# Hybrid decoder block on eight cores: the convolution's halo in two copies, its shifts on two queues, its gated product behind tile 17

## The diff under test

The halo's low half is copied in two DMAs, each issued by ScalarE right behind the eviction it needs, and added in two parts, the first ahead of the scores of the last head. `u1` is shifted by two DMAs on SyncE's queue and `u2` by two on ScalarE's, the long ones of 127 and 126 rows undivided (six DMAs on one queue before). ScalarE's stand ahead of the first tile's `pthi`. The taps lie in three places, one loaded later. `conv_gated` moves from tile 12 to tile 17, and the first weighed output no longer waits for `conv_sum`. Some weight loads change their place among SyncE's issues.

```diff
-CONV_AT = 12
+CONV_AT = 17
...
+        def shift(eng, dst, by):
+
+            eng.dma_start(dst[by:P, :], u[0:P - by, :]).then_inc(u_out, 16)
+
+        def shift_halo(eng, dst, by):
+            eng.dma_start(dst[0:by, :], uh[HALO - by:HALO, :]).then_inc(u_out, 16)
...
@@ SyncE
-            for r in range(LATE, LATE + 3):
+            for r in range(LATE, LATE + 2):
                 load(("r", r))
-            sp.wait_ge(conv_c, 3)
-            sp.dma_start(halo_low[0:HALO, :, :], halo_in[HALO:2 * HALO, :, :]).then_inc(halo_out, 16)
-            for r in range(LATE + 3, LATE + 5):
+            sp.wait_ge(sel_read, NH)
+            sp.dma_start(taps[0][:, :], a["conv_w"][0].partition_broadcast(P)).then_inc(taps_in, 16)
+
+            sp.wait_ge(u_ok, 1)
+            shift(sp, u1, 1)
+            for r in range(LATE + 2, LATE + 4):
                 load(("r", r))
-
             sp.wait_ge(u_ok, 2)
-            for dst, by in ((u1, 1), (u2, 2)):
-                sp.dma_start(dst[by:by + 64, :], u[0:64, :]).then_inc(u_out, 16)
-                sp.dma_start(dst[by + 64:P, :], u[64:P - by, :]).then_inc(u_out, 16)
-            for dst, by in ((u1, 1), (u2, 2)):
-                sp.dma_start(dst[0:by, :], uh[HALO - by:HALO, :]).then_inc(u_out, 16)
-            for r in range(LATE + 5, LATE + 8):
+            shift_halo(sp, u1, 1)
+            for r in range(LATE + 4, LATE + 8):
                 load(("r", r))
...
@@ GpSimd
             pool.wait_ge(taps_in, 48)
-            pool.wait_ge(u_ok, 2)
-            pool.tensor_tensor(conv[:, :], u[:, :], taps[:, 2, :], ALU.mult).then_inc(own_pool, 1)
-            pool.wait_ge(u_out, 96)
-            pool.tensor_tensor(u1[:, :], u1[:, :], taps[:, 1, :], ALU.mult).then_inc(own_pool, 1)
-            pool.tensor_tensor(u2[:, :], u2[:, :], taps[:, 0, :], ALU.mult).then_inc(own_pool, 1)
+            pool.wait_ge(u_ok, 1)
+            pool.tensor_tensor(conv[:, :], u[:, :], conv[:, :], ALU.mult).then_inc(own_pool, 1)
+            pool.wait_ge(u_out, 64)
+            pool.tensor_tensor(u1[:, :], u1[:, :], taps[1][:, :], ALU.mult).then_inc(own_pool, 1)
+            pool.tensor_tensor(u2[:, :], u2[:, :], taps[0][:, :], ALU.mult).then_inc(own_pool, 1)
...
@@ ScalarE
             act.activation(halo_in[0:2 * HALO, 0, :], psum[0:2 * HALO, 7, :], ACT.Copy).then_inc(conv_c, 1)
+            act.wait_ge(conv_c, 2)
+            act.dma_start(halo_low[0:HALO, 0, :], halo_in[HALO:2 * HALO, 0, :]).then_inc(halo_out[0], 16)
             exps(2, False)
             exps(2, True)
             exps(3, False)
             wait_stage(act, "ch")
             act.activation(halo_in[0:2 * HALO, 1, :], psum[0:2 * HALO, 4, :], ACT.Copy).then_inc(conv_c, 1)
+            act.wait_ge(conv_c, 3)
+            act.dma_start(halo_low[0:HALO, 1, :], halo_in[HALO:2 * HALO, 1, :]).then_inc(halo_out[1], 16)
             exps(3, True)
...
             hi_to("o00")
+            act.wait_ge(u_ok, 2)
+            shift(act, u2, 2)
+            shift_halo(act, u2, 2)
...
@@ VectorE
+            def add_halo(n):
+
+                dve.wait_ge(halo_out[n], 16)
+                did(dve.tensor_tensor(halo_in[0:HALO, n, :], halo_in[0:HALO, n, :], halo_low[0:HALO, n, :], ALU.add))
+
             for j in (2, 3):
+                if j == 3:
+                    add_halo(0)
                 masked_selected(j)
...
             dve.wait_ge(conv_c, 3)
-            dve.wait_ge(halo_out, 16)
-            did(dve.tensor_tensor(halo_in[0:HALO, :, :], halo_in[0:HALO, :, :], halo_low[0:HALO, :, :], ALU.add))
+            add_halo(1)
             settle()
...
                 if gr == 0:
                     dve.wait_ge(wgt_ok, 1)
-                    dve.wait_ge(conv_sum, 1)
```

More of the change, by code:

```diff
@@ L314, in hymba_block @@
         nsa = at("nsa", kib(R_XB, 28), [P, NH * HD])
-        taps = at("taps", kib(R_XB, 22), [P, 3, CONV])
+        taps = [at("taps0", kib(R_DIST), [P, CONV]), at("taps1", kib(R_KS, 24), [P, CONV])]
         u = at("u", kib(R_X, 21), [P, CONV])
@@ L386, in hymba_block @@
         conv_sum, stored_act = sem("conv_sum"), sem("stored_act")
-        halo_out, wgt_ok = sem("halo_out"), sem("wgt_ok")
+        halo_out, wgt_ok = [sem("halo_out0"), sem("halo_out1")], sem("wgt_ok")
         fin_dve = sem("fin_dve")
@@ L539, in _ @@
             for n in range(3):
-                sp.dma_start(taps[:, n, :], a["conv_w"][n].partition_broadcast(P)).then_inc(taps_in, 16)
+                if n:
+                    sp.dma_start((taps[1], conv)[n - 1][:, :], a["conv_w"][n].partition_broadcast(P))\
+                        .then_inc(taps_in, 16)
             for name in ("o00", "o01"):
```

## The computation

```python
u = _rmsnorm(h, norm1_g[l])
proj = u @ w_in[l]
cb, cc, ch, q, kc, vc, ksl, vsl, kw, vw, g = jnp.split(proj, _split_points(), axis=-1)
conv_out = _short_conv(cb, cc, ch, conv_w[l])
...
nsa_out = _nsa(qh, kvs(kc), ...)
mixed = jnp.concatenate([_rmsnorm(conv_out, gn_conv_g[l]), _rmsnorm(nsa_out, gn_nsa_g[l])], axis=-1)
h = h + mixed @ w_out[l]
u2 = _rmsnorm(h, norm2_g[l])
h = h + (jax.nn.silu(u2 @ w_gate[l]) * (u2 @ w_up[l])) @ w_down[l]
...
def _short_conv(b_gate, c_gate, h, conv_w):
    u = c_gate * h
    up = jnp.pad(u, ((0, 0), (CONV_K - 1, 0), (0, 0)))
    S = u.shape[1]
    conv = sum(conv_w[i] * up[:, i:i + S] for i in range(CONV_K))
    return b_gate * conv
```

## Where the time went without the edit

| | before |
|---|---|
| median of 3 runs, us | 298.79 (298.16 to 299.05) |
| profiled execution: time, span of its slowest core, us | 299.9, 298.1 |
| TensorE busy, share of the span | 272.4 us, 91% |
| VectorE, ScalarE, GpSimd busy | 73%, 61%, 33% |
| DMA queue of SyncE | 63.71 MB, 72.3% of 16 engines' span |

### One profiled run, no edit

How to read it: one execution, slowest core, us unless ns; L and a number is a source line. 1 busy time by engine, 2 the same in 40 slices (tenths; PEclk the granted TensorE clock), 3 DMA queues, 4 the chain that set the end, 5 groups by cost and what they waited for, 6 DMA issues and landing times.

```text
span 298.1 us, 4091 instructions; the slowest of 8 cores (294.0 to 298.1 us)
## 1 busy us (share of the span) xinstructions
PE 272.4 (91%) x1465; PEld 228.6 (77%) x1465; DVE 216.6 (73%) x302; ACT 180.7 (61%) x288; POOL 99.6 (33%) x73
## 2 busy tenths in 40 slices
PE   3898699999999999999498989989999999999791
PEld 3788589999988966567487977768888888888780
DVE  1999989412393086774776775999999999987754
ACT  4888313124005455956456676799878878885743
POOL 0768999519500955567709300000000000000000
PEclk9999669999999989999989999999999999999997
DMA  7995113797599696947563992889999999999301
GB/s 154 305 281 128 37 35 86 177 277 188 155 260 296 172 272 188 244 136 176 189 185 123 269 312 93 240 255 267 286 346 314 329 335 340 323 320 319 131 4 70
DMA packets 23668, 64.23 MB, mean 215 GB/s; under 512 B 3551, under 2 KB 6367, under 8 KB 23648
## 3 DMA queue, kind: packets, MB, share of 16 engines
q1 hardware_dynamic: 23360, 63.71, 72.3%
q10 hardware_dynamic: 288, 0.27, 0.3%
HBM read 60.81 MB, written 0.52 MB: 206 GB/s over the span
## 4 chain that ended last, share of the span: by engine, by line
PE 61%; DVE 14%; DMA 13%; issue 5%; ACT 3%; POOL 2%; SPq 1%; DVEq 0%; ACTq 0%; POOLq 0%
PE psum L947 15%; PE psum L948 14%; PE psum L949 14%; DMA raw<-w_d 7%; PE psum L1074 5%; DVE xBlo L1372 4%; PE psum L1128 4%; DVE rstd L1378 3%; PE psum L1049 2%; DMA halo_low<-halo_in 2%; DMA raw<-w_s 2%; DMA u<-uh 2%; DVE rlo L1352 2%; PE psum L1208 1%; DVE halo_in L1589 1%
## 5 line engine op out<-in xcount | busy, mean ns | idle before, releaser
L692 ACT ACTIVATE rhi<-raw 128x1024 fp32r<-128x1024 f32 (+1 forms) x83 | 85.1, 1051 | 34.7 <-PE psum L949 29.1
L1352 DVE TENSOR_TENSOR rlo<-raw,rhi 128x1024 fp32r<-128x1024 f32 x70 | 82.5, 1222 | 6.1 <-ACT rhi L692 4.4
L586 POOL TENSOR_TENSOR rlo<-raw,rhi 128x1024 fp32r<-128x1024 f32 (+1 forms) x21 | 48.9, 2339 | 42.9 <-ACT rhi L692 31.0
L947 PE MATMUL psum<-rhi,vhi 128*128 128x512 f32 (+1 forms) x96 | 36.4, 379 | 1.3 <-issue 1.3
L949 PE MATMUL psum<-rhi,vlo 128*128 128x512 f32 (+1 forms) x96 | 35.7, 372 | 0.0
L948 PE MATMUL psum<-rlo,vhi 128*128 128x512 f32 (+1 forms) x96 | 35.7, 372 | 0.0
L947 PE MATMUL psum<-xBhi,wshi 128*128 128x320 f32 x64 | 21.6, 338 | 4.0 <-DVE xBlo L1372 3.8
L846 ACT ACTIVATE pthi<-psum 128x512 fp32r<-128x512 f32 (+1 forms) x28 | 16.2, 608 | 12.9 <-PE psum L1184 12.9
L1605 DVE TENSOR_TENSOR ptlo<-psum,pthi 128x512 fp32r<-128x512 f32 (+1 forms) x28 | 18.4, 684 | 5.5 <-ACT pthi L846 5.1
L1399 DVE TENSOR_TENSOR tmp<-psum,rstd 128x640 f32<-128x640 f32 (+1 forms) x10 | 6.8, 709 | 21.0 <-PE psum L949 21.0
L947 PEld LDWEIGHTS psum<-rhi,vhi 128*128 128x128 f32 x96 | 18.1, 188 | 5.1 <-ACT vhi L891 2.1
(11 more groups left out here) (239 smaller groups left out, 633.2 us busy)
## 6 DMA issues: line engine op xcount, KB each, us to landing
raw<-w_gate SPq DMA_DIRECT2D x22, 512.0 KB, 11.8
raw<-w_up SPq DMA_DIRECT2D x22, 512.0 KB, 12.2
raw<-w_d SPq DMA_DIRECT2D x22, 512.0 KB, 17.3
raw<-w SPq DMA_DIRECT2D x8, 512.0 KB, 7.0
raw<-w_o SPq DMA_DIRECT2D x8, 512.0 KB, 6.5
raw<-x_b SPq DMA_DIRECT2D x8, 320.0 KB, 5.5
raw<-w_s SPq DMA_DIRECT2D x8, 256.0 KB, 6.6
raw<-w_q SPq DMA_DIRECT2D x4, 512.0 KB, 7.8
```

Of the source, the lines that this page charges most:

```text
L586: pool.tensor_tensor(dst, raw_of(p, n), as_f32(hi), ALU.subtract).then_inc(lo_pool, 1)
L692: act.activation(dst, raw_of(p, n), ACT.Copy).then_inc(w_hi, 1)
L947: pe.matmul(out, s_hi, m_hi_, start=start, stop=False)
L1352: dve.tensor_tensor(dst, raw_of(p, n), as_f32(hi), ALU.subtract).then_inc(lo_dve, 1)
```

## Expected

Where the change acts, TensorE was taken to wait for VectorE. An earlier restart (1.7 us), the later wait (1.6 us) and the clock (0.5 us), put together at about 3.6 us, gave 295.3 us, range 293.2 to 298.2.

## Timing with the edit

Slower: a run takes 0.94% more time than it did.

The changed kernel took 301.29 us (median, 300.76 to 301.63) against 298.48 us before (298.79 in the table ahead, which has one run less), a ratio of 1.0094 with a 95% interval of 1.0071 to 1.0116. It is slower by 0.9%, clear of the noise, and outside the predicted range.

A forecast was written before the change was run, and what follows sets the result against it.

The forecast's parts named there:

- when the halo product is ready: VectorE's halo product, with half the halo copied early, ready at about 143 to 145 us instead of 147.5.
- The warning: Second add again behind GpSimd, ScalarE's first eviction 1.5 us later, weights limiting the tail: 299.5 us; slower given 0.07.
- The term that was nearly right in size: From halo product through ScalarE's two DMA issues and first eviction to TensorE: about 2.5 us, where 0.7 was enough.
- The later wait: TensorE's later waits for weighed outputs go, saving 1.6 us (or 2.2), as the convolution's sum comes some 6 us earlier.
- The clock: The slow clock after TensorE's long stop, 0.85 granted in 144 to 150 us, may give back 0.5 us.
- three terms: TensorE's earlier restart 1.7 us, the later wait 1.6 us, the slow clock 0.5 us; given as together about 3.6 us.
- the tail passes a gain on: From 200 to 260 us TensorE, busy at full clock, should pass on the gain unless transfers (DMA share about 1.0) hold it.

The follow-up runs named there:

- run 5: The changed kernel with u2's DMAs back on SyncE and GpSimd's two subtractions held until VectorE has made the branch weights (wgt): 294.53 us, ratio 0.9855.
- both edits: The changed kernel with u2's DMAs back on SyncE and GpSimd's two subtractions held until the halo product is done: 298.35 us, ratio 0.9983.

## Looking back

### Why the prediction was wrong

**The main cause.** The change put ScalarE's first probability eviction behind the halo product and behind two DMA issues, while the product itself came no earlier on the cores that set the time, because VectorE's two instructions for it stood behind two subtractions of GpSimd. On the slowest core TensorE stopped for 6.09 us where it had stopped for 3.85 us, and restarted 2.2 us later, counted from the eviction of the second halo half (13.35 us against 11.13). With only the two DMAs of `u2` (the convolution's input shifted by two rows) moved back to SyncE, and ScalarE's wait with them, the kernel took 298.22 us instead of 301.29, as before the change (298.48), and TensorE restarted at 11.0 us on its slowest core. All other parts of the change together moved the time by nothing clear of noise: ratio to before 0.9984 (0.9967 to 1.0002).

**The step that failed: when the halo product is ready.** The prediction said 143 to 145 us instead of 147.5, some 6 to 8 us after that eviction. It was 10.3 us on five of eight cores, no earlier than before (10.1 to 10.5). The halo's low half is copied down by a DMA, VectorE adds it and multiplies, and this product releases the rest. Splitting the copy shortened the wrong piece: on those five cores the product was ready when VectorE got through between GpSimd's subtractions, not when the copy landed. The copy landed between 3.4 and 5.8 us after the eviction, GpSimd began at 4.67 us. On the two cores where it landed about 1 us ahead, add and product took 0.68 and 0.74 us and the core ended at 290 us. On a third it landed 0.3 us ahead: the add was free, the product took 2.74 us and was ready at 7.8 us, and the core ended at 294.9 us. On the five where it lost, they took 1.7 to 2.9 and 2.7 us and the core ended at 295.5 to 298.9 us. Not all of these distances are the race's: some cores reach the eviction 2 us ahead of others. Of two that reached it at 135.0 and 135.1 us, the one that won the race ended at 290.2 us and the one that lost it at 295.5. The time is that of the slowest of eight cores, so a race that is lost on five gives nothing.

**The warning was right and its price too small.** The prediction had seen that an add of 3.13 us had ended 1.1 us after GpSimd's work, and named a repeat of it, with a later first eviction, as the strongest way to a loss. It put that way at 299.5 us, together with weights that limit the tail, and a slower kernel at a chance of 0.07. The repeat was the usual case on the slow cores, the loss was 2.8 us, and the tail had no part in it: from 220 to 260 us TensorE was busy throughout.

**That GpSimd was the holder is shown.** With GpSimd's two subtractions held until the product was done, the same instructions took 0.68 and 0.74 us on all eight cores, and the product was ready after 5.1 to 7.1 us. On the six cores of the changed kernel where they met a subtraction, each ended only when the subtraction that was running had ended, on core 4 both 0.54 us behind it. Not every VectorE instruction is held: with GpSimd held until the product and `u2` on SyncE, on the slowest core, `ptlo` took 0.67 us beside a running subtraction (0.67 to 0.69 us over its 28 tiles) and the reciprocal of 128x24 took 0.30 us, while the tensor_scalar on `rsum` ahead of it took 1.38 us instead of 0.16. What decides which of them are held was not tested.

**The term that was nearly right in size.** For the way from the product over ScalarE's two DMA issues and its eviction to TensorE the prediction gave 2.5 us, where 0.7 was enough before. It was 3.0 us (1.5 us of issue, 0.6 of eviction, 0.7 of `ptlo`, and small gaps). On top of an unchanged 10.3 us it is the loss. With the product at 5.1 to 7.1 us TensorE did restart earlier than before the change, at 8.1 to 10.1 us, but that kernel took 298.66 us, as part of it was lost again behind the restart.

**The later wait was mis-sized.** The prediction took 1.6 us for the first weighed output no longer waiting for the convolution's sum, since that sum would come some 6 us earlier. It did not come earlier: it ended 23.2 to 24.5 us after the eviction before the change and 23.4 to 25.9 us after it, because GpSimd stood until 18.3 to 20.8 us for the shifted rows (18.1 to 19.4 before). Nor had it held TensorE for 1.6 us. These are TensorE's two later waits for `ptlo` on the slowest core before, and its only later one on the slowest core after:

```profile
163.43 0.50 PE L1199 MATMUL psum<-pthi,vcc 63*128 63x512 f32 x1 [0.79 <-DVE ptlo L1605]
...
175.15 0.50 PE L1199 MATMUL psum<-pthi,vwin 128*128 128x512 f32 x1 [0.85 <-DVE ptlo L1605]
```

```profile
177.28 0.50 PE L1213 MATMUL psum<-pthi,vwin 128*128 128x512 f32 x1 [0.84 <-DVE ptlo L1626]
```

Only the first stood behind the sum. On the other seven cores VectorE had waited 0.9 to 1.6 us for the sum, but TensorE stood for 0.3 us or less. A gain of that size cannot be seen in the whole stretch: from the restart to the first output projection matmul the cores took 30.9 to 32.3 us before, and 31.1 to 32.2 us with `u2` back on SyncE on those that restarted at 11 us. With the gated product behind tile 17 a new wait came up there as well: on four cores of that run TensorE stood 1.3 to 1.8 us for VectorE's sum of the attention parts (`nsa`), which none did before.

**The clock gave nothing back.** The 0.5 us expected from the slow clock behind the stop did not come: the stop got longer, and the granted clock was 0.54 from 150 to 156 us on the slowest core, against 0.87 before. On cores 1 and 2, with stops of 0.61 and 0.88 us, it was 1.00 there, on the other six, with stops of 3.65 to 6.12 us, 0.54 to 0.85. The prediction's three terms, 1.7, 1.6 and 0.5 us, also add up to 3.8 us and not 3.6, which changes nothing here.

**That the tail passes a gain on was right.** With GpSimd's subtractions held until VectorE had made the branch weights, and `u2` on SyncE, the kernel took 294.53 us, ratio 0.9855 (0.9827 to 0.9882). TensorE then restarted 7.4 to 8.1 us after the eviction on every core, and the slowest core ended at 293.0 us in its profile. The step in between teaches as much: with `u2` on SyncE too, but GpSimd held only until the halo product, the restart was as early (7.4 to 7.7 us) and the time 298.35 us. On its slowest core the small VectorE instructions that make the branch weights, `rsum` and `wgt`, took 1.38 and 1.94 us beside the subtractions, where they took 0.16 and 0.18 us with the subtractions behind them, and TensorE stopped there a second time, for 1.80 to 2.75 us on the eight cores. No core without a GpSimd instruction beside `wgt` had such a stop (the table of run 5). So the collision had only moved. The kernel before, with GpSimd held until the product and nothing else changed, shows it again: its first stop, 3.5 to 3.9 us long without the hold, shrank to between 0.16 and 2.55 us, a second one of 1.7 to 2.75 us came up, and it took 299.23 us, ratio 1.0024 (1.0001 to 1.0046).

**What stays open.** Which part of the 3.0 us between product and TensorE weighs more, the wait of ScalarE or its two issues, was not separated. Why the copy of 4 KB took from 2.8 to 5.2 us on the different cores, counted from its issue, was not tested either, nor why the new wait for `nsa` comes up. And no run held GpSimd until the branch weights in the kernel before, so how much of the 4 us of the fastest kernel is owed to the rest of the change, and not to that hold, is not known.

### What to carry to other kernels

When a small instruction takes three times its free length, look at what the neighbour engine runs in that span before shortening what comes ahead of it: here VectorE's two halo instructions took up to 2.90 and 2.74 us instead of 0.68 and 0.74 and ended just behind GpSimd's subtractions, and on the slow cores only moving GpSimd's work made them end earlier. Ask of every wait put into an engine's program what of that engine's queue now stands behind it; here two DMA issues ahead of an eviction cost the wait for their data, 1.5 us of issue and the overlap, since that eviction had started 4.4 us ahead of the product's end before. Read all cores, since the slowest one sets the time, and after moving a blocker check the next instructions that it can meet.

### What the runs showed of the hardware that was not expected

- A VectorE instruction waiting for GpSimd got in between two GpSimd instructions that followed each other at once. On the slowest core of the changed kernel the second subtraction started at 144.10 us, the add ended at 144.68 us, and the pair of subtractions took 5.12 us instead of 4.77. The next VectorE instruction was then held until behind the end of the second one (2.71 us instead of 0.74).
- Even 128x24 elements are held: with both edits, on the slowest core, `wgt` took 1.94 us beside a running subtraction, and 0.18 us with the subtractions behind it (run 5), while the reciprocal ahead of it took 0.30 us in either case.
- With ScalarE issuing the halo copy, GpSimd's start moved from 3.9 us after the eviction to 4.67 us: ScalarE's rounding ahead of it started at 3.5 us instead of 2.8. That the issue (0.57 us) is what moved it is read from the traces; no run put it back.
